# Quad's weight units spread over ranks 1 and 2, and scatter adds placed between weight quarters

## What was changed

The quad's four up parts move to steps 17, 19, 20 and 21 (`FOUR_BEHIND` names rank and expert), the quad becomes step 22 and stands between the second and third expert of rank 2; the order of the loads follows. No weight quarter is converted ahead of tanh any more: all four quarters of the next expert's in unit come after it. In VectorE's order, the first two adds of a scatter go ahead of the quarters, the other two behind the first two quarters. The condition `n == FOUR - 1` would put out quarters ahead of the quad's tanh; with rank 2 in fp32 no converted expert starts at that step.

```diff
+FOUR_BEHIND = ((1, 1), (1, 3), (2, 0), (2, 1))
 def expert_order():
...
-    ins, outs = [], []
-    for e in range(PER_GROUP):
-        u_in = add("in", 1, e, 0)
-        ins.append(add("in", 7, 0, e))
-        one(1, e, u_in, add("out", 1, e, 0))
-    for e in range(PER_GROUP):
-        u_in = add("in", 2, e, 0)
-        if e == 0:
-            four(7, ins, [add("out", 7, 0, part) for part in range(2)])
-        one(2, e, u_in, add("out", 2, e, 0))
-    return units, hidden
+    ins, outs, parts = [], [], {}
+    for rank in (1, 2):
+        for e in range(PER_GROUP):
+            u_in = add("in", rank, e, 0)
+            if (rank, e) == (2, 2):
+                four(7, ins, [add("out", 7, 0, part) for part in range(2)])
+            if (rank, e) in FOUR_BEHIND:
+                parts[len(hidden)] = len(ins)
+                ins.append(add("in", 7, 0, len(ins)))
+            one(rank, e, u_in, add("out", rank, e, 0))
+    return units, hidden, parts
...
-        FOUR_AT = FOUR - PER_GROUP
+        FOUR_AT = min(FOUR_PARTS)
...
         for x, n in enumerate(EXPERT_STARTS):
-            early = 2 if SPLIT_STEP[n - 1] else 0
-            BEFORE_TANH[n - 1] += [(x, "in", q) for q in range(early)]
-            AFTER_TANH[n - 1] = [(x, "in", q) for q in range(early, 4)] + AFTER_TANH[n - 1]
-            AFTER_TANH[n] += [(x, "out", q) for q in range(4)]
+            AFTER_TANH[n - 1] = [(x, "in", q) for q in range(4)] + AFTER_TANH[n - 1]
+            (BEFORE_TANH[FOUR] if n == FOUR - 1 else AFTER_TANH[n]).extend((x, "out", q) for q in range(4))
...
+                    for step in SCATTERS[n][:2]:
+                        add(*step)
                     if n < N_HIDDEN:
-                        for piece in AFTER_TANH[n]:
+                        for piece in AFTER_TANH[n][:2]:
+                            subtract_piece(piece)
+                    for step in SCATTERS[n][2:]:
+                        add(*step)
+                    if n < N_HIDDEN:
+                        for piece in AFTER_TANH[n][2:]:
                             subtract_piece(piece)
                     if n == N_HIDDEN and L < LAYERS - 1:
                         subtracts(L + 1, 0, 1)
-                    for step in SCATTERS[n]:
-                        add(*step)
...
-                    if FOUR_AT <= n < FOUR:
-                        four_part(n - FOUR_AT)
+                    if n in FOUR_PARTS:
+                        four_part(FOUR_PARTS[n])
```

More of the change, by code:

```diff
@@ L655, in build_program @@
         J_PT2 = [jobs.take(6 + i % 2)[0] for i in range(5)]
-        MOE_UNITS, HIDDEN = expert_order()
+        MOE_UNITS, HIDDEN, FOUR_PARTS = expert_order()
         N_UNITS, N_HIDDEN = len(MOE_UNITS), len(HIDDEN)
```

## What the kernel has to compute

```
g_sel = argmax(sum of the top 2 of each group's four biased scores)
e_idx = g_sel * 4 + top2(scores in the group);  gate = scores / their sum
for each expert e:  hid = silu(x @ w1[e]) * (x @ w3[e]);   y += gate * (hid @ w2[e])
x = layer_norm(ALPHA * x + y)
```

## Baseline

| | before |
|---|---|
| median of 3 runs | 2334.89 us (2332.27 to 2334.97) |
| the profiled execution | 2338.21 us, span 2336.1 us |
| TensorE products busy | 2163.9 us (93%) |
| VectorE busy | 1081.3 us (46%) |
| ScalarE busy | 696.5 us (30%) |
| bytes moved | 433.52 MB, mean 186 GB/s |

### Profiler output for the unedited kernel

How to read it: one execution, slowest core, us unless ns; L and a number is a source line. 1 busy time by engine, 2 the same in 40 slices (tenths; PEclk the granted TensorE clock), 3 DMA queues, 4 the chain that set the end, 5 groups by cost and what they waited for, 6 DMA issues and landing times.

```text
span 2336.1 us, 27478 instructions
## 1 busy us (share of the span) xinstructions
PE 2163.9 (93%) x11288; PEld 1630.4 (70%) x11288; DVE 1081.3 (46%) x1669; ACT 696.5 (30%) x1101; POOL 60.9 (3%) x98
## 2 busy tenths in 40 slices
PE   5999999999997889999999989998899999899987
PEld 3667778756686659979998754555499987545553
DVE  3333332526442236556645642354466466424543
ACT  3111222312211124443543311233235432112330
POOL 0000000100000000000000200000000002000000
PEclk9999999999997899999999989999999999899999
DMA  9555331222221135535433168889454331689892
GB/s 369 240 220 220 145 134 59 102 93 79 102 109 37 36 129 189 194 114 179 149 127 127 67 246 328 362 342 369 163 172 156 109 127 67 254 328 362 342 368 108
DMA packets 53884, 433.52 MB, mean 186 GB/s; under 512 B 7169, under 2 KB 8449, under 8 KB 17537
## 3 DMA queue, kind: packets, MB, share of 16 engines
q1 hardware_dynamic: 49904, 423.35, 47.0%
q10 hardware_dynamic: 3856, 8.42, 1.0%
HBM read 430.71 MB, written 1.05 MB: 185 GB/s over the span
## 4 chain that ended last, share of the span: by engine, by line
PE 57%; issue 35%; DVE 4%; DMA 1%; ACT 1%; DVEq 1%; POOL 0%; POOLq 0%; SPq 0%; ACTq 0%
PE bank L2725 25%; PE bank L2718 9%; PE bank L3428 5%; PE bank L3426 4%; PE bank L3483 3%; PE bank L3481 2%; PE bank L2662 1%; PE bank L3496 1%; PE bank L3352 1%; PE bank L2869 1%; PE bank L2827 1%; DVE ring_lo L2587 1%; DMA ring<-in_early 1%; DMA ring<-in_l_moe_in 1%; PE bank L3458 1%
## 5 line engine op out<-in xcount | busy, mean ns | idle before, releaser
L2725 PE MATMUL bank<-X_HI,ring_lo 128*128 128x256 f32 x1472 | 269.2, 284 | 2.1 <-issue 2.1
L2725 PE MATMUL bank<-HT_HI,W_HI 128*128 128x512 f32 (+1 forms) x704 | 240.2, 341 | 9.3 <-DVE ring_lo L1769 5.1
L2725 PE MATMUL bank<-HT_HI,ring_lo 128*128 128x512 f32 (+1 forms) x704 | 240.8, 342 | 0.0
L2725 PE MATMUL bank<-HT_LO,W_HI 128*128 128x512 f32 (+1 forms) x704 | 238.9, 339 | 0.0
L2725 PEld LDWEIGHTS bank<-X_HI,ring_lo 128*128 128x128 f32 x1472 | 229.5, 190 | 3.9 <-issue 3.8
L1135 ACT ACTIVATE W_HI<-ring 128x2048 fp32r<-128x2048 f32 x66 | 126.4, 1915 | 295.6 <-PE bank L2725 227.1
L2725 PE MATMUL bank<-HT_LO,ring_lo 128*128 128x256 f32 x736 | 208.1, 283 | 0.0
L1769 DVE TENSOR_TENSOR ring_lo<-ring,W_HI 128x2048 fp32r<-128x2048 f32 x66 | 151.1, 2289 | 55.3 <-ACT W_HI L1135 55.3
L2126 DVE TENSOR_TENSOR ring_lo<-ring,ring_lo 128x2048 fp32r<-128x2048 f32 (+2 forms) x64 | 143.3, 2247 | 44.1 <-ACT ring_lo L1329 43.0
L2725 PEld LDWEIGHTS bank<-HT_HI,W_HI 128*128 128x128 f32 x704 | 133.9, 190 | 36.7 <-issue 17.1
L2725 PEld LDWEIGHTS bank<-HT_HI,ring_lo 128*128 128x128 f32 x704 | 135.2, 192 | 14.7
(11 more groups left out here) (547 smaller groups left out, 3634.6 us busy)
## 6 DMA issues: line engine op xcount, KB each, us to landing
ring<-in_early SPq DMA_DIRECT2D x64, 2048.0 KB, 7.9
ring<-in_l_moe_in SPq DMA_DIRECT2D x38, 2048.0 KB, 13.3
ring<-in_l_dense SPq DMA_DIRECT2D x62, 1024.0 KB, 4.9
ring<-in_l_moe_out SPq DMA_DIRECT2D x12, 2048.0 KB, 13.5
slot<-in_l_moe_in SPq DMA_DIRECT2D x10, 2048.0 KB, 9.9
HT<-in_l_moe_in SPq DMA_DIRECT2D x8, 2048.0 KB, 10.7
slot_xg<-in_l_moe_in SPq DMA_DIRECT2D x8, 2048.0 KB, 11.4
ring<-in_l_moe_out SPq DMA_DIRECT2D x14, 1024.0 KB, 11.8
```

The costliest lines, as they stand in the source:

```text
L2725: last = mm(out, a, b, start=start and n == 0, stop=stop and n == 2)
```

## Expected

TensorE was taken to set the time in the expert part. Savings of 5.3 + 3.4 + 3.4 + 1.7, about 14 us a layer, 28 us in all, with 1 us a layer given back, led to 2309 us, between 2300 and 2323.

## Measured

Run time went down by 1.2%.

| | before | after |
|---|---|---|
| median of 4 runs | 2334.93 us (2332.27 to 2335.8) | 2307.93 us (2300.16 to 2310.93) |
| ratio, 95% interval | | 0.9881 (0.9855 to 0.9907) |
| the profiled execution | 2338.21 us, span 2336.1 us | 2306.78 us, span 2305.0 us |

On the page of the changed kernel the amount of work is the same; only its placing differs.

What follows compares the result with a forecast made beforehand.

Steps and rivals of the forecast that it cites:

- first gap: Before rank 1's second pair of scatter products, second step: TensorE waits 5.26 us (second layer) for VectorE's adds behind weight quarters.
- second gap: Before rank 1's last down product: TensorE waits 3.43 us for the out quarters, with nothing put in between.
- half clock behind the gaps: TensorE's products after the two waits: granted clocks of 0.66 and 0.83 lose some 3.4 and 1.7 us.
- One us a layer is given back: Expert part: an up product may wait for its first quarter, the quad's step before its down product; together 1 us.
- Transfers do not take over: Expert part: the weights' transfers should not become the limit, though near saturation around the gaps.
- feared waits of 6 to 8 us for rank 2's units: Strongest way to slower: rank 2's units arrive late, TensorE waits 6 to 8 us in several steps; slower 0.04.
- 2345 us: Whole kernel's time near which late rank 2 units, with half clock after each wait, would end; slower 0.04.
- dip in the transfers' share between the two gaps (0.42): Weights' transfers drop to 0.42 between the gaps because slots wait for TensorE; those 6 us come back.

## Afterwards

### Why the prediction was right

The forecast was 2309 us, the kernel took 2307.93 us, and nearly all of the saving of 27.0 us is that of two causes, each shown by itself. That the forecast came within about 1 us is in part luck: the interval of the ratio puts the saving between 21.7 and 33.9 us, and, as the points below show, terms that were too high offset a wait that was left out. Main cause one: in each layer TensorE waited 5.3 us ahead of two scatter products, because VectorE's adds, which free their banks, stood behind the conversion of eight weight quarters. Moving the adds alone saved 14.3 us; with the rest of the change made and the adds left in their old place only 12.0 us were saved instead of 27.0. Main cause two: in each layer TensorE waited 3.4 us ahead of rank 1's last down product for the conversion of its weights, because the quad's step, with its up products already done, put nothing between. Spreading the quad alone removed that wait and saved 11.9 us. Both waits were followed by a stretch of products at half clock, which went with them.

Point by point:

- *The first gap comes from the order of the adds (5.3 us a layer).* Mostly right. With the adds moved alone, 2.7 and 1.6 us of it were left, since ScalarE's rounding of the two quarters that it still did ahead of tanh waited 6.2 us for a late weight unit (first layer) and held up tanh; with the units loaded earlier but the adds in their old place, 3.9 us were left. The prediction named the order only; the late unit was a second, smaller part: 1.4 us (5.3 - 3.9) when it was cured first, the 1.6 to 2.7 us that were left when the adds were.
- *The second gap comes from an empty step (3.4 us a layer).* Right: it stayed at 3.43 us when only the adds moved and went with the spread.
- *The half clock behind the gaps costs 3.4 and 1.7 us.* The products from the first gap to the next transpose took 6.5 us before and 3.7 us after in the second layer, and the last down product of rank 1 took 4.45 us before and 2.85 us after. That is 2.8 and 1.6 us. The first was put too high because a mean granted clock also counts half clock while the engine still waits: it was 0.67 already between 2230 and 2231 us, and the first product started at 2231.28.
- *One us a layer is given back, by an up product that waits for its first quarter and by the quad's step.* About right: an up product waits 0.2 us for a quarter (first layer alone) and the quad's step 0.6 us.
- *A gap left out.* Two steps ahead of the first gap TensorE waited 1.5 us a layer for adds of the same kind, those of the scatter before. It was not in the sum; it went when the adds alone were moved and stayed at 1.5 us when the quad alone was spread.
- *Transfers do not take over.* Right: no wait of TensorE in the two expert parts of the changed kernel ends with a transfer, so the feared waits of 6 to 8 us for rank 2's units did not come (the 2345 us named for them were not worked out from a row). The dip in the transfers' share between the two gaps (0.42) is gone in the second layer, where the two 10 us stretches between the same places now show 1.01 and 0.99; a smaller dip, 0.69, lies around the first place, and no wait follows it.

With the measured sizes a layer should gain 5.3 + 2.8 + 3.4 + 1.6 + 1.5 - 0.8 = 13.8 us; the two expert parts of the profiled executions gained 14.0 and 15.8 us. Of the second layer's surplus, 1.2 us lie at its start, where the two halves of the first up product began 8.5 us apart before and 7.4 us after: for the 36 narrow products between them the granted clock was 0.76 before and 1.00 after. The traces divide by the place of the adds (7.4 us in all three kernels with the adds moved, 8.5 to 8.8 us in the three without, one trace each), so it may belong to the change, which the prediction did not foresee; what links the two is open. The other 0.8 us of the surplus are not traced. The third part of the change, conversion of all quarters behind tanh, is worth nothing measurable: with two quarters converted ahead of tanh again the ratio was 0.9879 (0.9847 to 0.991) beside 0.9881 (0.9855 to 0.9907). What it is worth with the adds moved but the quad in its old place, where the unit is late, was not tried.

The Trainium skill, page "Perfetto Trace Analysis", section "Identifying the Most-Contended Engine", says that TensorE's busy share does not measure how near it is to its limit; this trace agrees, with 93% before and after a saving of 27.0 us.

### What to carry to other kernels

An operation that frees a buffer for the bounding engine should stand in its own engine's order ahead of work that nobody needs yet, above all ahead of work that waits for that same bounding engine: here four out quarters could start only when TensorE had finished, and the adds that TensorE needed next stood behind them. In this kernel it also paid to put the step without up products of its own where no other step's conversion must be hidden. When costing such a gap, add the half-clock products behind it, but count them from the first product and not from the mean clock of the stretch.

### What the runs showed of the hardware

After the long waits TensorE ran at half clock for a while (its lower level of 1.2 GHz instead of 2.4): behind the 3.9 us wait, with the quad's spread alone, products of 128x512 began 0.43 us apart, and some 5 us later 0.22 us apart. With the adds moved alone, a wait of 2.7 us also brought such a fall (granted clock 0.90 and 0.93 in the two stretches of 10 us around and behind it), while one of 1.6 us in the other layer of the same run left the clock at 1.00. A fall also came without a wait just ahead of it: in the first layer the granted clock was 0.71 over 36 products of 128x4 that followed each other without a gap, in the kernel before and in the changed one. The Trainium skill, page "TensorE: Matmul & The Clock Gate", section "What's actually happening", says that the throttled state is the default and activity releases it; the fall with the 3.9 us wait and the rise under the products behind it agree, and the two spacings are near its two levels.
